# Another order for the input stage of the second block: index products inside dense tiles, earlier latents, grouped rotary columns

**Trace summary.** The page is one execution under the profiler, slowest core; times in us unless marked ns, Lnnn a source line. Parts: engine busy times, 40 slices in busy tenths (PEclk is TensorE's granted clock), DMA queues, the critical chain, the costliest instruction groups (busy, mean ns, idle before and its releaser), DMA issues.

```text
span 3085.5 us, 36449 instructions
## 1 busy us (share of the span) xinstructions
PE 2935.8 (95%) x14749; PEld 2376.2 (77%) x14772; DVE 1515.0 (49%) x1842; ACT 730.7 (24%) x1144; POOL 1056.3 (34%) x465
## 2 busy tenths in 40 slices
PE   7999999999999999989979998999989999999997
PEld 7788878778888887757766576777878888888886
DVE  2853244643333335537999534765455333333337
ACT  4101124432000123532101564544022000111101
POOL 1333324454444443433513003000334444444441
PEclk6999999999999999979989998999999999999998
DMA  7441114232111122351312000000421111111111
GB/s 290 137 137 42 40 40 132 88 90 76 48 48 48 48 89 89 91 145 33 91 51 80 15 1 1 2 2 29 160 72 48 42 48 51 49 49 48 48 48 61
DMA packets 250698, 208.54 MB, mean 68 GB/s; under 512 B 20699, under 2 KB 236266, under 8 KB 250058
## 3 DMA queue, kind: packets, MB, share of 16 engines
q1 hardware_dynamic: 247546, 198.37, 20.7%
q10 hardware_dynamic: 3024, 8.39, 0.7%
HBM read 184.84 MB, written 20.97 MB: 67 GB/s over the span
## 4 chain that ended last, share of the span: by engine, by line
PE 80%; DVE 14%; ACT 3%; issue 2%; SPq 1%; POOL 1%; DMA 0%; DVEq 0%; ACTq 0%; POOLq 0%
PE PS L1110 17%; PE PS L1120 16%; PE PS L863 13%; PE PS L1056 9%; DVE MB L2284 6%; PE PS L1072 5%; PE PS L1289 4%; PE PS L847 3%; PE PS L1333 3%; PE PS L1239 2%; PE PS L1263 2%; PE PS L1170 1%; PE PS L909 1%; PE PS L940 1%; PE PS L1255 1%
## 5 line engine op out<-in xcount | busy, mean ns | idle before, releaser
L736 POOL TENSOR_TENSOR WHI<-RAW,ZERO 128x1024 fp32r<-128x1024 f32 x168 | 321.0, 1911 | 1438.3 <-PE PS L863 460.2
L738 POOL TENSOR_TENSOR WLO<-RAW,WHI 128x1024 fp32r<-128x1024 f32 x168 | 455.5, 2711 | 13.2
L749 POOL TENSOR_TENSOR WLO<-RAW,WHI 128x1024 fp32r<-128x1024 f32 x88 | 211.0, 2398 | 316.8 <-ACT WHI L1455 302.7
L863 PE MATMUL PS<-H,WHI 128*128 128x512 f32 x864 | 272.2, 397 | 12.7 <-DVE L L1784 7.9
L863 PE MATMUL PS<-L,WHI 128*128 128x512 f32 x864 | 269.1, 393 | 0.0
L863 PE MATMUL PS<-H,WLO 128*128 128x512 f32 x864 | 268.5, 392 | 0.0
L1569 ACT ACTIVATE RL<-PS 128x1024 f32<-128x1024 f32 x48 | 49.3, 1027 | 879.9 <-PE PS L1110 879.9
L2196 DVE TENSOR_TENSOR FT<-RL 128x1024 f32<-128x1024 f32 x48 | 92.8, 1934 | 321.0 <-ACT RL L1569 321.0
L1056 PE MATMUL PS<-H,WHI 128*128 128x512 f32 x512 | 202.9, 396 | 12.6 <-POOL WLO L749 11.2
L1056 PE MATMUL PS<-L,WHI 128*128 128x512 f32 x512 | 200.6, 392 | 0.0
L1056 PE MATMUL PS<-H,WLO 128*128 128x512 f32 x512 | 200.6, 392 | 0.0
(11 more groups left out here) (334 smaller groups left out, 5695.0 us busy)
## 6 DMA issues: line engine op xcount, KB each, us to landing
RAW<-w_fc SPq DMA_DIRECT2D x96, 512.0 KB, 3.9
RAW<-w_ff SPq DMA_DIRECT2D x64, 512.0 KB, 3.9
RAW<-w_in SPq DMA_DIRECT2D x62, 512.0 KB, 3.8
ADA<-w_ada SPq DMA_DIRECT2D x32, 512.0 KB, 5.4
RAW<-w_out SPq DMA_DIRECT2D x24, 512.0 KB, 3.8
ADA_FIRST<-w_ada SPq DMA_DIRECT2D x16, 512.0 KB, 9.3
x_scratch<-X SPq DMA_DIRECT2D x2, 4096.0 KB, 16.5
X<-x_scratch SPq DMA_DIRECT2D x2, 4096.0 KB, 12.8
```

What stands on the lines that cost most here:

```text
L736: nc.gpsimd.tensor_add(WHI[j][:, 0:n], RAW[j][:, 0:n], ZERO[:, 0:1].to_broadcast([P, n])).then_inc(s_whi, 1)
L738: nc.gpsimd.tensor_sub(WLO[j][:, 0:n], RAW[j][:, 0:n], WHI[j][:, 0:n].bitcast(F32)).then_inc(s_w, 1)
L749: nc.gpsimd.tensor_sub(WLO[w % 2][:, :], RAW[w % 2][:, :], WHI[w % 2][:, :].bitcast(F32)).then_inc(s_w, 1)
L863: last = mm(bank(b + t), wt[:, k, :], a[:, k * S + t * HALF:k * S + (t + 1) * HALF], start=(k == 0 and n == 0), stop=(k == KC - 1 and n == 2))
```

**Timings so far.**

| what | before |
| --- | --- |
| time, median of 3 runs | 3088.87 us (3085.89 to 3090.69) |
| time of the profiled execution | 3087.68 us, span 3085.5 us |
| mean granted clock of TensorE | 0.964 of full speed |
| busy: PE, DVE, ACT, POOL | 2935.8, 1515.0, 730.7, 1056.3 us |
| chain that ended last, by engine | PE 80%, DVE 14%, ACT 3%, issue 2% |

**Computes.**

```python
def second_block(x, positions, attn_norm_g, w_in, b_gate, q_latent_norm_g, kv_latent_norm_g,
              w_uq, w_ukv, w_branch_a, w_branch_b, w_out, mlp_norm_g, w_ff1, w_ff2, rel_bias, final_norm_g):
    ...
        h = rmsnorm(x, attn_norm_g[l])
        z = h @ w_in[l]
        a_q, a_k, a_v, i_q, i_k, i_w, c_q, c_kv, k_r, g = split_cols(z, IN_SIZES)
        y_a = dsa_sparse_attention(a_q, a_k, a_v, i_q, i_k, i_w, positions, rel_bias)
    ...
        qb = (rmsnorm(c_q, q_latent_norm_g[l]) @ w_uq[l]).reshape(bsz, L, B_HEADS, B_QK_DIM)
        q_nope, q_rope = jnp.split(qb, [B_NOPE_DIM], axis=-1)
        q_rope = apply_rope(q_rope, cos[:, :, None], sin[:, :, None])
        kvb = (rmsnorm(c_kv, kv_latent_norm_g[l]) @ w_ukv[l]).reshape(bsz, L, B_HEADS, B_NOPE_DIM + B_V_DIM)
        k_nope, v_b = jnp.split(kvb, [B_NOPE_DIM], axis=-1)
        k_rope = apply_rope(k_r, cos, sin)
        y_b = mla_attention(q_nope, q_rope, k_nope, k_rope, v_b)
        gates = jax.nn.sigmoid((g + b_gate[l]).astype(jnp.float32)).astype(x.dtype)
    ...
        merged = gates[:, :, 0] * (y_a @ w_branch_a[l]) + gates[:, :, 1] * (y_b @ w_branch_b[l])
        x = x + merged @ w_out[l]
        h2 = rmsnorm(x, mlp_norm_g[l])
        x = x + jnp.square(jax.nn.relu(h2 @ w_ff1[l])) @ w_ff2[l]
    return rmsnorm(x, final_norm_g)
```

**Patch.**

- The order of the tiles: the latents (cq, cq, ckv) come right after the index tiles, before the values and attention queries.
- The 24 index products no longer run alone: they are issued between the steps of the last index tile (8) and of the first latent tile (16). GpSimd's selects of the diagonal come one tile earlier in its list.
- Of the remaining tiles of this stage the high parts are made on ACT instead of GpSimd.
- The squares of the latents are taken on ACT, and their sums, roots and products come earlier in the lists of the engines; the rotated key is made between the bits of the selection, not behind it, and its table before the index scores.
- `w_uq` is loaded with the rotary columns of all heads grouped. Four of the 17 up-projections then hold the rotary columns alone, and DVE turns four heads in one instruction; ACT copies the other columns of two heads from one bank. The store of X is cut into eight pieces among the weight loads.
- At the start of the kernel the scale is made as a row of 1024 columns (two matmuls of 512 columns for each tile), copied to SBUF by ACT and turned by eight small matmuls. The first pair of dense tiles runs its first four steps alternately, then the rest of tile 0, then the rest of tile 1.

```diff
...
@@ -494,12 +497,12 @@
         Z_OPEN = len(Z_TILES)
         Z_TILES += [("akik", AK, None)] + [(*z, 1) for z in Z_HALVES]
         Z_INDEX = len(Z_TILES)
+        Z_TILES += [("cq", CQ, None), ("cq", CQ + P, None), ("ckv", CKV, None)]
+        Z_ROPE = len(Z_TILES)
         Z_TILES += [("avkr", AV, None)]
         Z_TILES += [("aq", AQ + P * i, None) for i in range(4)]
-        Z_TILES += [("cq", CQ, None), ("cq", CQ + P, None), ("ckv", CKV, None)]
         Z_GATE = len(Z_TILES)
         Z_TILES += [("gate", GT + P * i, 1) for i in range(5)]
-        LATENT_SUMS = len(Z_TILES) + 1
         Z_TILES += [("gate", GT + P * i, None) for i in range(5, 16)]
...
@@ -528,6 +531,10 @@
 
         Z_LO = M1E.lo
         UPS = 17
+        ROPE_UPS = 4
+        INDEX_SLOTS = [{2: (0, 1), 4: (2, 3), 6: (4, 5), 7: (6, 7)},
+                       {2: (8, 9), 3: (10, 11), 4: (12, 13, 14), 5: (15, 16, 17), 6: (18, 19, 20), 7: (21, 22, 23)}]
+        X_STORED = 16 + 16 * KC
...
-                if i == Z_OPEN + 2:
-
-                    sp.wait_ge(c_xn, 4 * KC)
-                    sp.dma_start(xs, X[:, :]).then_inc(s_xs, 16)
+                if i == 4:
+                    sp.wait_ge(s_lo, M1E.lo)
+                    sp.dma_start(T2S[:, :].bitcast(I32), positions_2.partition_broadcast(P)).then_inc(s_pos2, 16)
+                if 5 <= i < 5 + KC:
+                    k = i - 5
+                    sp.wait_ge(c_xn, 3 * KC + k + 1)
+                    sp.dma_start(xs[:, k * S:(k + 1) * S], chunk(X, k)).then_inc(s_xs, 16)
+                if i == Z_ROPE:
 
                     sp.wait_ge(c_lop, 16)
                     sp.wait_ge(c_lod, 16)
-                    sp.dma_start(T2S[:, :].bitcast(I32), positions_2.partition_broadcast(P)).then_inc(s_pos2, 16)
-                    q = WUQ[:, :].rearrange("p (k h n) -> p k h n", k=2, h=B_HEADS)
                     qd = w_uq_2.rearrange("(k p) (h n) -> p k h n", p=P, n=B_QK)
                     for k in range(2):
-                        sp.dma_start(q[:, k, :, 0:B_QK], qd[:, k, :, :]).then_inc(s_wuq, 16)
-                        sp.dma_start(q[:, k, :, 96:112], qd[:, k, :, 80:96]).then_inc(s_wuq, 16)
-                        sp.dma_start(q[:, k, :, 112:128], qd[:, k, :, 64:80]).then_inc(s_wuq, 16)
+                        nope = WUQ[:, k * S:k * S + HALF].rearrange("p (h n) -> p h n", h=B_HEADS)
+                        rope = WUQ[:, k * S + HALF:k * S + 768].rearrange("p (h n) -> p h n", h=B_HEADS)
+                        swap = WUQ[:, k * S + 768:(k + 1) * S].rearrange("p (h n) -> p h n", h=B_HEADS)
+                        sp.dma_start(nope, qd[:, k, :, 0:64]).then_inc(s_wuq, 16)
+                        sp.dma_start(rope, qd[:, k, :, 64:96]).then_inc(s_wuq, 16)
+                        sp.dma_start(swap[:, :, 0:16], qd[:, k, :, 80:96]).then_inc(s_wuq, 16)
+                        sp.dma_start(swap[:, :, 16:32], qd[:, k, :, 64:80]).then_inc(s_wuq, 16)
...
-            for i in range(Z_INDEX):
-                if i == 8:
+            for i in range(len(Z_TILES)):
+                if i == Z_OPEN:
                     chain_lows(3, 0)
                 low_part(Z0 + i)
-                if i == 8:
+                if i == Z_OPEN:
                     chain_lows(3, 2)
-            pool.wait_ge(s_whi, Z0 + Z_INDEX)
-            for i in range(Z_INDEX, len(Z_TILES)):
-                w = Z0 + i
-                split(w % 2, w, loads(w))
-                if i == Z_INDEX + 2:
+                if i == Z_INDEX + 1:
 
                     for b in range(2, NB):
                         pool.wait_ge(s_idx, IDX_HEADS * (b - 1))
...
+            pool.wait_ge(s_whi, BR0)
             for w in range(BR0, MLP2):
                 split(w % 2, w, loads(w))
                 if w == BR0 + 1:
@@ -904,10 +915,9 @@
             for k in range(KC):
                 m = 2 * k + 1
                 pe.wait_ge(s_ada_first[m % 12], 16 * (m // 12 + 1))
-                for i in range(8):
-                    at = 64 + 8 * k + i
-                    last = mm(bank(6)[:, at:at + 1], ADA_FIRST[m % 12][:, i * P:(i + 1) * P], SILC[:, k:k + 1],
-                              start=True, stop=True)
+                for t in range(2):
+                    last = mm(bank(4 + t)[0:1, :], SILC[:, k:k + 1], ADA_FIRST[m % 12][:, t * HALF:(t + 1) * HALF],
+                              start=(k == 0), stop=(k == KC - 1))
...
             ada(1)
+            pe.wait_ge(s_scale, KC + 1)
+            for i in range(8):
+                last = mm(bank(6)[:, 64 + i:65 + i], SCALE_ROW[:, i * P:(i + 1) * P], ones[0:1, :], start=True, stop=True)
+            last.then_inc(s_scale, 1)
 
             def opening_pair():
 
                 for j in range(2):
                     pe.wait_ge(s_w, j + 1)
                 pe.wait_ge(s_xnc, NB)
-                for k in range(KC):
+                order = [(k, j) for k in range(4) for j in range(2)] + [(k, j) for j in range(2) for k in range(4, KC)]
+                for k, j in order:
                     pe.wait_ge(s_nlo, k + 1)
-                    for j in range(2):
-                        hi, lo = k_n(WHI[j], KC, P), k_n(WLO[j], KC, P)
-                        for n, (wt, a) in enumerate(((hi, H), (hi, L), (lo, H))):
-                            for e in range(2):
-                                last = mm(bank(4 * j + e), wt[:, k, :], half(a, k, e),
-                                          start=(k == 0 and n == 0), stop=(k == KC - 1 and n == 2))
-                        if k == KC - 1:
-                            last.then_inc(s_mm, 1)
+                    hi, lo = k_n(WHI[j], KC, P), k_n(WLO[j], KC, P)
+                    for n, (wt, a) in enumerate(((hi, H), (hi, L), (lo, H))):
+                        for e in range(2):
+                            last = mm(bank(4 * j + e), wt[:, k, :], half(a, k, e),
+                                      start=(k == 0 and n == 0), stop=(k == KC - 1 and n == 2))
+                    if k == KC - 1:
+                        last.then_inc(s_mm, 1)
 
 
...
-            def index_scores():
-                pe.wait_ge(*reads(Z0 + Z_INDEX - 1))
+            def index_weights():
...
-                        last.then_inc(s_ixp, 1)
-                        m += 1
+
+            def index_product(m):
+                b, h = 2 + m // IDX_HEADS, m % IDX_HEADS
+                w = P * (b + 1)
+                if m == 0:
+                    pe.wait_ge(*reads(Z0 + Z_OPEN))
+                if m == 2 * IDX_HEADS:
+                    pe.wait_ge(*reads(Z0 + Z_INDEX - 1))
+                if m == 1:
+                    pe.wait_ge(s_iw, 1)
+                if m >= 2:
+                    pe.wait_ge(s_rel, m - 1)
+                rows = slice(64 * (h % 2), 64 * (h % 2) + 64)
+                q0 = (h // 2) * S + b * P
+                for c in range(0, w, HALF):
+                    n = min(HALF, w - c)
+                    last = mm(bank(2 + 4 * (m % 2), 2)[:, c:c + n], IQB[rows, q0:q0 + P], IKB[rows, c:c + n],
+                              start=True, stop=True)
+                last.then_inc(s_ixp, 1)
+
+            def index_products(i, k):
+                if i == 0 and k == 0:
+                    index_weights()
+                for m in INDEX_SLOTS[i].get(k, ()):
+                    index_product(m)
+
+            def latent_sums():
+                pe.wait_ge(s_lacc, 3)
+                for t in range(NB):
+                    mm(bank(6)[:, t:t + 1], IWT[:, t * P:(t + 1) * P], ones, start=True, stop=False)
+                    last = mm(bank(6)[:, t:t + 1], RT[0][:, t * P:(t + 1) * P], ones, start=False, stop=True)
+                last.then_inc(s_ss, 1)
+                for t in range(NB):
+                    last = mm(bank(7)[:, t:t + 1], RT[1][:, t * P:(t + 1) * P], ones, start=True, stop=True)
+                last.then_inc(s_ss, 1)
+
+            def latent_spreads():
+                pe.wait_ge(s_rs, 7)
+                for b, roots in ((2, RS), (6, LRS)):
+                    for t in range(NB):
+                        last = mm(bank(b, 2)[:, t * P:(t + 1) * P], roots[:, t:t + 1].to_broadcast([P, P]), ident,
+                                  start=True, stop=True)
+                    last.then_inc(s_bc, 1)
+
+            def between(i, k):
+                if i in (Z_INDEX - 1, Z_INDEX):
+                    index_products(i - Z_INDEX + 1, k)
+                if i == Z_ROPE + 1 and k == 2:
+                    latent_sums()
+                if i == Z_ROPE + 3 and k == 1:
+                    latent_spreads()
...
                 if e is None:
-                    product(Z0 + i, ready=chain_ready(3) if i == Z_OPEN else None)
+                    product(Z0 + i, ready=chain_ready(3) if i == Z_OPEN else lambda k: between(i, k))
...
                 else:
-                    half_up(Z0 + i, e, (H, L))
-                if i == Z_INDEX - 1:
-                    index_scores()
-
...
             pe.wait_ge(s_eva, M2.act)
             for u in range(UPS):
```

(198 more changed lines are left out.)

**Forecast.** The prediction took DVE's chain through the selection to set the end where the change acts; 38 + 8 + 21 + 10 + 5 = 82 us, less 5 us for new waits, gave 3012 us, range 2985 to 3040.

**Outcome.** New time over old: 0.9736, so faster.

The changed kernel takes 3006.31 us (median of 4 runs, 3001.35 to 3010.49) against 3089.29 us before: a ratio of 0.9736, with a 95% interval of 0.9721 to 0.9751. The profiled execution has a span of 3000.6 us and a mean granted clock of 0.985; busy are PE 2890.3, DVE 1482.2, ACT 756.3 and POOL 1012.6 us.

The account below looks back on a forecast made before the run.

Parts of the forecast that it names:

- the bound up to the mask: Index products through selection, 1422.7 to 1687.2 us: DVE sets the end where the change acts, with TensorE's dense tiles running beside it.
- the five stretches: Whole span cut at weight split, first count, last mask, last copy of V, end: forecast 15, 38, 8, 21, 0 us less.
- Earlier start of the selection: Index scores to selection: products inside dense tiles, selects forward, X's store moved start it some 38 us earlier.
- The products inside dense tiles: Index products issued inside dense tiles instead of alone: 11 us of the selection's earlier start.
- the stall of 9.2 us ahead of the last index tile: TensorE idle between 1340 and 1360 us, put down to X's store ahead of the weights: 9 us of the earlier start.
- The selection itself: Selection on DVE: about 8 us shorter with the squares gone and GpSimd no longer making high parts.
- From the mask to the attention: Mask to attention, 46.1 us: four wide rotary products leave ACT's 21 copies as bound at some 25 us, 21 us less.
- The opening: Kernel's start: two wide matmuls per step, about 10 us net, and the hidden weight split, 5 us.
- The first norm's scale: Opening's eight steps, 3.2 us each on one-column matmuls: two wide ones take half, about 10 us net.
- The weight split behind the first pair of tiles: Opening, behind the first pair: its low part alone takes 3.2 us; the new order hides the split, 5 us.
- TensorE was to stay ahead of DVE: Dense tiles beside the selection: TensorE loses its stalls too, so it stays ahead.
- the feared way to a slower end: Interleaved products stall TensorE inside its tiles, longer lists delay weight splits, TensorE bounds the stage: 3100 us; slower given 0.03.

**Why the prediction was right, and where its terms were off.**

The prediction said 3012 us, in a range of 2985 to 3040; it was 3006.31. The direction was right, and so was the bound up to the mask: from the index scores through the selection one chain on DVE sets the end, and the way to the attention was shortened ahead of the selection, inside it and behind it. The main cause of the 83 us is this stretch, with 59 us between the two traces; 18 us more come from the opening. That the total was met so closely is luck: against their forecasts the five stretches brought 7.9 us less, 6.5 more, 6.7 less, 3.4 more and 7.6 more, which nearly cancels.

1. **Earlier start of the selection: forecast 38 us, measured 30.1.** The prediction put the 18.9 us between the index block and the selection down to GpSimd, which did a later tile first. That step failed as it was put: with GpSimd's selects alone moved forward the kernel before took 3083.23 us, a ratio of 0.9994. A second gate stood beside it, the rotary table, which waited in ACT's list behind the reading of the next tile and then stood ahead of the selection in DVE's. In the trace before, only GpSimd's part shows in the chain, a split of the later tile and then the six selects (start us, duration, piece):

```profile
1415.02 1.89 POOL WHI L736
...
1419.42 3.00 POOL SCO L810 x6
```

   With both moved the selection started 15.7 us earlier and the time fell to 3064.72 us (ratio 0.9935). The change moves both, and between last score and first count 16.1 us became 0.8; the prediction saw one gate.
2. **The products inside dense tiles were to bring 11 us of that, and brought DVE some 2.** From the transposes of the index weights to the last score it took 41.9 us before and 44.7 after (1328.79 to 1373.49 us), with a piece of two dense tiles in between. The last score is 14.7 us earlier since all of it begins 17.5 us earlier: the stall of 9.2 us ahead of the last index tile is gone, and the products no longer wait for the end of that tile. With the products in one block again, at half the clock, the selection started only some 2 us later. From the first product to the last the chain there has 27.3 us of products and 7.6 of ACT's copies; inside the tiles it has 20.7 and 3.6, but 15.6 of dense steps between them. The placement pays on TensorE instead, which with the products in one block ends its tiles 12.8 us later, for a time of 3017.3 us. The prediction put the stall down to the store of X ahead of the weights, and that isn't shown: with X stored in one transfer in the changed kernel (3016.38 us) the weights were not late, and other work was. In the trace before, SP also issued six loads of up-projection weights between that store and the weights of the last index tile, and was busy with them for 17.9 us. The runs don't separate the store from these loads.
3. **The selection itself: forecast 8 us, measured 14.5.** The cause that was forecast, fewer high parts on GpSimd and the squares gone, was right and its size too small. In the traces the three short instructions that close each bit took 31.7 us before and 23.7 after, two more on a few columns 3.6 and 0.3, and the mask's arithmetic 41.1 and 36.9; the squares took 4.9 and left, the rotated key took 5.7 and came. The short ones before (line, names and shapes, count | busy us, mean ns | idle before):

```profile
L2312 DVE SCALAR_TENSOR_TENSOR CAND<-KEY,FLIP 128x6 int32<-128x6 int32 x31 | 12.4, 400 | 1.0
...
L2315 DVE TENSOR_SCALAR NEXT<-REACH 128x6 int32<-128x6 f32 x31 | 10.3, 332 | 1.1
...
L2316 DVE TENSOR_TENSOR KEY<-KEY,NEXT 128x6 int32<-128x6 int32 x31 | 9.0, 290 | 1.1
```

   With the high parts back on GpSimd in the changed kernel these three took 37.9 us, the selection was 12.1 us longer and the time 3023.7 us. The 4.2 us on the mask's arithmetic are not shown to come from the high parts: with them on GpSimd it took 31.5 us, less than either, as only one tile's split fell beside it. The Trainium skill, "SBUF — State Buffer", section "Who interferes with whom", states that VectorE and GpSimd share a pair of ports, which some VectorE instructions need, and that in the modes that use both ports whichever starts second waits for the whole of the other's instruction; the form of `tensor_scalar` that also writes out its accumulator is not among these. The traces agree: before, the short instructions have a median of 166 to 171 ns and a longest of 1.9 to 2.3 us, GpSimd's splits take 1.9 and 2.4 us, and the counts, which write their accumulator, keep their 942 to 944 ns in all three kernels. One short instruction of the changed kernel starts at 1385.30 us, in a split that runs from 1384.85 to 1387.27 us, and ends at 1387.30 us.
4. **From the mask to the attention: forecast 21 us, measured 14.3.** The step that failed is the bound. The prediction took 21 copies on ACT, 1.02 us each, for what remains. It is TensorE: between DVE's first rotary product, 1.2 us, and the last copy, 1.0 us, the chain is three pieces of up-projections, 29.5 us in sequence, and ACT's copies wait for them. This term is read from the two traces; no run had the grouped columns alone.

```profile
1625.58 15.70 PE PS L1249 x32
1641.27 6.87 PE PS L1254 x16
1648.14 6.88 PE PS L1259 x16
```

5. **The opening: forecast 15 us, measured 18.4, and 19 us when it was the only change (3065.33 us).** The first norm's scale, made by two wide matmuls instead of eight narrow ones for each tile, was to give 10 net and gave 15.6, as the transposes between the matmuls also fell, from 1.81 to 1.02 us, when the clock came up. The weight split behind the first pair of tiles, hidden by the new order, was to give 5 and gave 2.4: the tile behind the pair starts 25.0 us after the pair's first matmul, against 27.4 before. TensorE had waited only 4.0 us for that split, so this term was too large from the start. No split stands between them any more, but the granted clock is 0.86 from 60 to 70 us, and the tile waits 1.0 us for ACT, which has two Sin in its list first.
6. **TensorE was to stay ahead of DVE.** It does up to the mask, by little. The index products inside its tiles, which were the feared way to a slower end, made it wait for ACT for 3.7 us in all. Its dense tiles end at 1609.3 us, 15 us ahead of the mask, and the first four up-projections fill most of that; it waits 2.3 us for DVE. How near the two are shows where the index products are put back in one block: its tiles then end 12.8 us later, and its up-projections set the end of the stage.
7. **The rest: 7.6 us in the traces, not forecast.** Of these 5.3 us lie in one stretch of the attention with the same instructions; the median times differ by 83 us, and both kernels scatter by 5 to 9 us between runs.

**What to carry to other kernels.**

When a consumer starts late, look for every gate that opens near its start, not only for the last: two that end within 2 us look like one in the chain, and here moving alone the one that the chain named gave nothing. In a stage with two long chains side by side, a change can pay only as far as the other chain goes; a placement that gives the critical engine next to nothing can still be what keeps the second one from taking over. Work on GpSimd can cost VectorE time where VectorE has many short instructions, and moving it to an ACT with time to spare was worth its price here.

**What the runs showed of the hardware.**

While TensorE ran one-column matmuls with hardly any idle time (busy for 19.87 of 20.00 us), its granted clock was 0.50, and with matmuls of 512 columns in their place it was 1.00. From 30 to 50 us the first line below is before (eight matmuls of one column for each tile), the second after (two of 512), with the granted clock as the third number from the end:

```profile
30.00:50.00 20.00, 19.87 (x96) 19.87 (x97) 13.74 (x16) 4.09 (x4) 0.00 (x0) 0.50 1.04 433
```

```profile
30.00:50.00 20.00, 19.74 (x84) 7.76 (x84) 13.88 (x16) 7.18 (x7) 0.00 (x0) 1.00 1.05 437
```

The Trainium skill, "TensorE: Matmul & The Clock Gate", section "What's actually happening", names the two levels, 1.2 and 2.4 GHz; the 0.50 and 1.00 here agree with them. The transposes between these matmuls fell from 1.81 to 1.02 us for eight with it.

The clock also goes with differences that the change doesn't make. Behind a wait for DVE in the attention, the same 285 matmuls took 45.8 us before and 40.5 after, at a mean granted clock of 0.82 and 0.93; the change leaves these instructions alone. The four runs of the changed kernel have mean clocks from 0.985, at 3001.35 us, to 0.982, at 3010.16 us. The stretch before, then after:

```profile
1882.90:1928.70 45.80, 43.58 (x285) 33.77 (x286) 15.04 (x47) 23.90 (x58) 4.28 (x3) 0.82 0.00 1
```

```profile
1804.70:1845.20 40.50, 38.27 (x285) 30.31 (x286) 15.08 (x48) 23.61 (x58) 4.30 (x3) 0.93 0.01 2
```
